# A two-layer decoder trunk on one core: a product moved behind a gather, two hand-overs cut in halves

## The chip, the cores and the metric

The kernel runs on one core of a Trainium2 chip. The core has TensorE (PE; its weight loads are listed as PEld), VectorE (DVE), ScalarE (ACT), GpSimd (POOL) and SyncE (SP), each with its own instruction stream; they meet at semaphores only. The metric is the device time of one launch in microseconds (us).

## The reference, cut to what matters

Two equal layers work on x, 256 tokens by 1024 features, in float32. Each layer has three mixing branches (window attention, gated linear attention, gated DeltaNet) whose merged result is added to x. Then come the two steps that the change touches:

```python
x = x + hierarchical_moe(rmsnorm(x, ffn_norm), ...)   # group top-1, then top-2 of its 8 experts
x = x + sigmoid(rmsnorm(x, ple_norm) @ w_ple_gate) * (p_i @ w_ple)
# one expert: (silu(xb @ w_gate_e[e]) * (xb @ w_up_e[e])) @ w_down_e[e]
# w_gate_e, w_up_e: 32 x 1024 x 512; w_down_e: 32 x 512 x 1024; w_ple: 256 x 1024
```

Each token takes two of 32 experts, and all 32 experts' weights (6 MB each) are read in both layers.

## The kernel before, in words

**Order.** Every engine's order is written out by hand, in one function per engine, inside a loop over the two layers. There is no planner: an engine does what stands next in its function and waits where a wait stands. A wait holds all that is behind it on the same engine.

**Experts.** Four experts form a round, with 32 token places each, so that 128 places fill the partitions. Two rounds are one pass of a hardware loop (`Fori`) whose count, with two other numbers, is read from a planned table into registers (`plan`) just ahead of the loop. A layer has 8 rounds here. A round's weights come as 6 chunks of 4 MB (gate, gate, up, up, down, down), a chunk in 4 transfers, through 4 chunk buffers. SyncE loads chunks 0 to 3 ahead of the stage; chunk n is loaded when chunk n-4 has been used (`s_ex_used`).

**Before the loop.** DVE chooses the experts, finds each token's place and writes the first selection matrix (`select(sel, 0)`, line 1967). PE transposes and gathers with it: `gather` (line 1180, 16 products, in the trace 32 instructions, since each float32 product shows as two) puts the rows of the chosen tokens in PSUM banks 4 and 5. DVE multiplies them by a gain, one bank after the other (`take_gathered`, line 1997), and signals `s_xg`. Beside that PE computes p times w_ple in four groups (`ple_product`, line 1153, two products of 512 columns each), which ACT copies out of PSUM (`take_ple`); the four results are used at the end of the layer. ACT also writes zeros to banks 0 to 3, where the experts' output is summed up, behind its fourth `take_ple`, and signals `s_sums0`; PE waits for that ahead of the loop. The table that DVE plans overflow rounds in lies over w_ple's buffer.

**A round on PE** (`expert_round`): gate products (`expert_in`, line 1198, bank 6), up products (bank 7), the scatter of the round before (`scatter_tile`, line 1186: four products add up into banks 0 to 3), the gather of the next round, transposes of weights and activation, and the down products (line 1236) into banks 4 and 5. ACT copies those to `ye` in one instruction of 1024 columns. Behind the loop the last scatter is done token tile by token tile, DVE adds the sums to x (line 2091) and PE transposes the result for the gate product (line 697). ACT's instructions all have line 1278 and the transposes of x line 691, those of helpers.

The lines that the change touches, and those they call:

Of the kernel before, what the change touches and what calls it, by code (L numbers as in the profile page):

```python
# [30 lines left out]
ACT = mybir.ActivationFunctionType  # L31
AX = mybir.AxisListType

P = 128
D = 1024
SEQ = 256
T = SEQ // P
# [16 lines left out]
CAP = 32  # L54
# [116 lines left out]
def _build(nc, a, ctx):  # L171
# [5 lines left out]
    def signal(name, per=1):  # L177
        return Signal(ctx.enter_context(nc.semaphore(name)), per)
# [122 lines left out]
    def down_slot(n):  # L301
        return expert_slot(n).rearrange("p (j k n) -> p j k n", j=TILES, k=2)
# [200 lines left out]
    s_sel = signal("selection_ready")  # L503
    s_selw = signal("weighted_selection_ready")
    s_ga = signal("gathered")
    s_xg = signal("gathered_taken")
    s_ex_used = signal("expert_chunk_used", CHUNKS)
    s_sig = signal("silu_tanh_ready")
    s_act = signal("act_ready")
# [1 line left out]
    s_swT = signal("weighted_selection_taken")  # L511
    s_hg_p = signal("act_transposed")
    s_hg = signal("act_taken")
    s_ye = signal("expert_out_taken")
    s_scat = signal("scattered")
    s_acc = signal("moe_done", T)
    s_pl_p = signal("ple_transposed")
# [154 lines left out]
    def _(pe):  # L672
# [7 lines left out]
        with pe.Fori(0, L_N) as L:  # L680
# [468 lines left out]
            def ple_product(i, bank):  # L1149

                t, f = divmod(i, 2)
                for k in range(2):
                    last = mm(ps[:, bank, :], pinT[:, k, t * P:(t + 1) * P], w_ple[:, k, f * 512:(f + 1) * 512],  # L1153
                              start=(k == 0), stop=(k == 1))
                last.then_inc(s_pw_p.sem, 1)
# [14 lines left out]
            mm(ps[:, 5, 2 * E:3 * E], table("ones"), chosen[:, 1, :], start=False, stop=True).then_inc(s_pos_p.sem, 1)  # L1170


            pe.wait_ge(s_pw.sem, s_pw.at(L, 2))
            ple_product(3, 7)

            def gather():

                for k in range(KT):
# [2 lines left out]
                                  sel[:, t].rearrange("p j s -> p (j s)"), start=(t == 0), stop=(t == T - 1))  # L1181
                return last

            def scatter_tile(t):
                for f in range(2):
                    last = mm(ps[:, 2 * t + f, :], selwT[:, t * P:(t + 1) * P], ye[:, f * 512:(f + 1) * 512],  # L1186
                              start=False, stop=False, skip_group_check=True)
                return last

            def expert_in(pp, r, up):  # L1190

                bank = 6 + up
                for c in range(2):
                    n = 6 * r + 2 * up + c
                    pe.wait_ge(s_ex[n % 4].sem, 192 * pp + 64 * (n // 4 + 1))
                    for k in range(4):
                        for j in range(TILES):
                            last = mm(ps[CAP * j:CAP * (j + 1), bank, :], xgT[:, 4 * c + k, CAP * j:CAP * (j + 1)],  # L1198
                                      in_slot(n)[:, j, k, :], start=(c + k == 0), stop=(c == 1 and k == 3))
                    last.then_inc(s_ex_used.sem, 1)  # L1200

            def expert_round(pp, gg, r):

                pe.wait_ge(s_xg.sem, gg + L + (r + 1))
                pe.wait_ge(s_swT.sem, gg + (r + 1))
                expert_in(pp, r, 0)

                pe.wait_ge(s_hg.sem, gg + (r + 1))
                expert_in(pp, r, 1)

                pe.wait_ge(s_ye.sem, gg + (r + 1))
                scatter_tile(0)
                scatter_tile(1).then_inc(s_scat.sem, 1)

                pe.wait_ge(s_sel.sem, gg + (r + 1))
                gather().then_inc(s_ga.sem, 1)

                pe.wait_ge(s_selw.sem, gg + (r + 1))
                pe.wait_ge(s_act.sem, gg + (r + 1))
                for t in range(T):  # L1220
                    last = tr(ps[:, 6, t * P:(t + 1) * P], selw[:, t].rearrange("p j s -> p (j s)"), ident)  # L1221
                last.then_inc(s_swT_p.sem, 1)

                for k in range(FT):
                    last = tr(ps[:, 7, k * P:(k + 1) * P], act_h[:, k:FF:FT], ident)
                last.then_inc(s_hg_p.sem, 1)

                pe.wait_ge(s_hg.sem, gg + (r + 2))
                pe.wait_ge(s_xg.sem, gg + L + (r + 2))
                for c in range(2):  # L1230
                    n = 6 * r + 4 + c
                    pe.wait_ge(s_ex[n % 4].sem, 192 * pp + 64 * (n // 4 + 1))
                    for k in range(2):
                        for f in range(2):
                            for j in range(TILES):
                                last = mm(ps[CAP * j:CAP * (j + 1), 4 + f, :],  # L1236
                                          hgT[:, 2 * c + k, CAP * j:CAP * (j + 1)],
                                          down_slot(n)[:, j, k, f * 512:(f + 1) * 512],
                                          start=(c + k == 0), stop=(c == 1 and k == 1))
                    last.then_inc(s_ex_used.sem, 1)  # L1240

            pe.wait_ge(s_pw.sem, s_pw.at(L, 3))
            pe.wait_ge(s_sel0.sem, L + 1)
            gather().then_inc(s_ga0.sem, 1)
            pe.wait_ge(s_pw.sem, s_pw.at(L, 4))
            pe.wait_ge(s_sums0.sem, L + 1)
            pe.wait_ge(s_tbl.sem, L + 1)
            base = plan(pe, L, BEFORE, 0, 4096)
# [4 lines left out]
                for r in range(2):  # L1253
                    expert_round(pp, 2 * pp, r)

            pe.wait_ge(s_ye.sem, 2 * last_pair + 3)
            for t in range(T):
                scatter_tile(t).then_inc(s_acc.sem, 1)

            pe.wait_ge(s_x.sem, s_x.at(L, T + 1))
            transpose_tile(2, x_block, 0)
# [12 lines left out]
    def _(act):  # L1276
        def fn(*args, **kw):
            return nc.scalar.activation(*args, **kw)  # L1278
# [9 lines left out]

        act.sem_inc(s_swT.sem, 1)
        act.sem_inc(s_hg.sem, 1)  # L1290
        act.sem_inc(s_ye.sem, 1)
        act.wait_ge(s_tab0.sem, 16)
        act.wait_ge(s_x0.sem, 16)
        with act.Fori(0, L_N) as L:
# [202 lines left out]
            with act.Fori(0, n_pairs) as g:  # L1497
                pp = base + g
                for r in range(2):
                    gg = 2 * pp  # L1500
                    act.wait_ge(s_ex_used.sem, CHUNKS * pp + (6 * r + 2))
                    fn(sig, ps[:, 6, :], ACT.Tanh, scale=0.5).then_inc(s_sig.sem, 1)
                    act.wait_ge(s_scat.sem, gg + (r + 1))
                    act.wait_ge(s_swT_p.sem, gg + (r + 2))
                    fn(selwT, ps[:, 6, 0:256], ACT.Copy).then_inc(s_swT.sem, 1)
                    act.wait_ge(s_hg_p.sem, gg + (r + 1))
                    fn(hgT.rearrange("p k n -> p (k n)"), ps[:, 7, :], ACT.Copy).then_inc(s_hg.sem, 1)
                    act.wait_ge(s_ex_used.sem, CHUNKS * pp + (6 * r + 6))
                    fn(ye.rearrange("p (f n) -> p f n", f=2), ps[:, 4:6, :], ACT.Copy).then_inc(s_ye.sem, 1)
            table_of(ACT.Sqrt)  # L1510
            rms_of_x(2)
            table_of(ACT.Tanh)
# [12 lines left out]
    def _(dve):  # L1525
# [47 lines left out]
        for L in range(L_N):  # L1573
# [421 lines left out]
            def take_gathered():  # L1995
                for half in range(2):
                    last = tt(xgT[:, 4 * half:4 * half + 4, :], ps[:, 4 + half, :].rearrange("p (k n) -> p k n", k=4),
                              over(col("ffn_norm")[:, 4 * half:4 * half + 4].unsqueeze(2), [P, 4, P]), ALU.mult)
                last.then_inc(s_xg.sem, 1)

            dve.wait_ge(s_ga0.sem, L + 1)
            take_gathered()
# [7 lines left out]
            upto, below = a_, b_  # L2010
            tt(below, upto, over_n, ALU.subtract)
            units_iota = over(iota[:, 0:OVERFLOW].unsqueeze(2), [P, OVERFLOW, E])
            tt(unit_of, over(upto.unsqueeze(1), [P, OVERFLOW, E]), units_iota, ALU.is_gt)
            dve.drain()
            tt(unit_lo, over(below.unsqueeze(1), [P, OVERFLOW, E]), units_iota, ALU.is_gt)
# [129 lines left out]
```

## Time and profile before

| | us |
|---|---|
| median of 3 runs | 1802.03 |
| the three runs | 1791.57, 1802.03, 1802.73 |
| the profiled execution, its own time | 1792.59 |
| its span | 1790.7 |
| PE busy | 1442.9 (81%) |
| weight loads busy | 836.0 (47%) |
| DVE busy | 395.4 (22%) |
| ACT busy | 223.9 (13%) |
| chain that ended last: PE | 55% |
| chain that ended last: DMA, and SyncE's queue | 32%, 10% |

The span goes from the first to the last recorded instruction; its own time has 1.9 us more around it. Layer 0 fills about the first 896 us, layer 1 the rest. Busy time is a sum over the whole run and says nothing of what is waited for; the chain follows the last instruction back from wait to wait. In a timeline, what stands in brackets is how long the engine was idle before the instruction, and what ended it; "issue" means that it was nothing the profile shows.

### The profile page before, as it was taken

What the parts mean: (1) busy time and instruction counts of PE and PEld (TensorE: products, weight loads), DVE (VectorE), ACT (ScalarE), POOL (GpSimd) and SP (SyncE); (2) the same over time, 40 slices, a digit from 0 to 9 for tenths busy, and PEclk for the clock granted to TensorE, in tenths of its full rate; (3) what the DMA queues carried; (4) which work ended last, traced back from release to release, by engine and by line L of the source; (5) the groups of instructions that cost most, each with busy time, mean ns of one, the idle gap of its engine ahead of it and who ended that gap; (6) DMA issues with size and microseconds to landing.
All of it is one profiled execution on the core that took longest, in us unless ns stands there. A gap on an engine that the chain in (4) does not pass through costs nothing.

```text
span 1790.7 us, 19469 instructions
## 1 busy us (share of the span) xinstructions
PE 1442.9 (81%) x7852; PEld 836.0 (47%) x7853; DVE 395.4 (22%) x755; ACT 223.9 (13%) x423; POOL 37.6 (2%) x36
## 2 busy tenths in 40 slices
PE   7999999997757665667899999999976566666668
PEld 6667888853212221222385677887522122212223
DVE  3442514134000000000244325141330000000002
ACT  1221312111000000000212222111200000000002
POOL 0011000000000000000000210000000000000000
PEclk9999999999787787887999999999998788878879
DMA  7332033397999999999452420334889999999992
GB/s 254 119 141 94 1 141 141 101 400 320 420 421 421 421 421 421 421 421 421 174 189 95 141 94 11 137 136 139 363 367 420 420 421 421 421 421 420 421 405 103
DMA packets 98640, 502.44 MB, mean 281 GB/s; under 512 B 7778, under 2 KB 10340, under 8 KB 48148
## 3 DMA queue, kind: packets, MB, share of 16 engines
q1 hardware_dynamic: 98068, 498.79, 69.4%
q0 software_dynamic: 512, 2.81, 0.4%
q8 instruction: 42, 0.69, 0.2%
q14 instruction: 18, 0.15, 0.0%
HBM read 500.53 MB, written 1.05 MB: 280 GB/s over the span
## 4 chain that ended last, share of the span: by engine, by line
PE 55%; DMA 32%; SPq 10%; DVE 1%; issue 1%; ACT 1%; DVEq 0%; ACTq 0%
PE ps L697 12%; DMA work<-in_w_gate_e 10%; DMA work<-in_w_down_e 10%; DMA work<-in_w_up_e 10%; PE ps L1015 9%; SPq L600 9%; PE ps L1198 6%; PE ps L1034 5%; PE ps L718 5%; PE ps L1120 3%; PE ps L1236 2%; PE ps L853 1%; PE ps L865 1%; PE ps L1153 1%; PE ps L1186 1%
## 5 line engine op out<-in xcount | busy, mean ns | idle before, releaser
L1198 PE MATMUL ps<-work 128*32 128x512 f32 x1536 | 261.9, 845 | 185.1 <-DMA work<-in_w_gate_e 92.7
L1278 ACT ACTIVATE work<-ps 128x512 f32<-128x512 f32 (+3 forms) x208 | 109.5, 552 | 1144.6 <-PE ps L1221 398.8
L1198 PEld LDWEIGHTS ps<-work 128*32 128x32 f32 x1536 | 60.0, 147 | 384.2 <-issue 162.7
L697 PE MATMUL ps<-ring,hT 128*128 128x512 f32 (+2 forms) x576 | 220.7, 540 | 3.9 <-DVE hT L1592 3.9
L1015 PE MATMUL ps<-hT,ring 128*128 128x256 f32 x768 | 169.1, 380 | 0.0
L1599 DVE SCALAR_TENSOR_TENSOR work<-work,ps 128x512 f32<-128x512 f32 (+1 forms) x44 | 32.3, 735 | 571.9 <-ACT work L1278 571.9
L697 PEld LDWEIGHTS ps<-ring,hT 128*128 128x128 f32 x576 | 105.6, 196 | 106.4 <-issue 102.6
L1015 PEld LDWEIGHTS ps<-hT,ring 128*128 128x128 f32 x768 | 145.3, 190 | 20.9 <-issue 1.4
L1198 PE MATMUL ps<-ring,work 128*32 128x512 f32 x512 | 87.9, 850 | 73.7 <-DMA ring<-in_w_gate_e 45.8
L1236 PE MATMUL ps<-work 128*32 128x512 f32 x768 | 99.2, 663 | 35.7 <-DMA work<-in_w_down_e 28.9
L1198 PEld LDWEIGHTS ps<-ring,work 128*32 128x32 f32 x512 | 23.5, 149 | 137.8 <-issue 137.8
L1034 PE MATMUL ps<-work,ring 128*128 128x256 f32 x384 | 85.1, 380 | 2.9 <-ACT work L1278 2.9
L718 PE MATMUL ps<-hT,ring 128*128 128x256 f32 x384 | 83.7, 380 | 2.0 <-DMA ring<-in_w_in 1.0
L1034 PEld LDWEIGHTS ps<-work,ring 128*128 128x128 f32 x384 | 72.6, 190 | 13.2 <-issue 3.5
L718 PEld LDWEIGHTS ps<-hT,ring 128*128 128x128 f32 x384 | 72.6, 190 | 12.2 <-DMA ring<-in_w_in 1.2
L1236 PEld LDWEIGHTS ps<-work 128*32 128x32 f32 x768 | 24.9, 119 | 103.8 <-issue 60.4
L1180 PEld LDWEIGHTS ps<-work,h 128*128 128x128 f32 x576 | 67.1, 192 | 8.6 <-issue 8.1
L1186 PE MATMUL ps<-hT,work 128*128 128x512 f32 x144 | 66.6, 605 | 2.3 <-ACT hT L1278 2.3
L2085 DVE SCALAR_TENSOR_TENSOR work<-work,ps 128x512 f32<-128x512 f32 x16 | 11.0, 687 | 258.3 <-PE ps L1198 258.0
L1180 PE MATMUL ps<-work,h 128*128 128x128 f32 x576 | 67.2, 275 | 0.0
L1120 PE MATMUL ps<-ring,work 128*128 128x512 f32 x128 | 55.7, 594 | 2.1 <-issue 2.1
L1186 PEld LDWEIGHTS ps<-hT,work 128*128 128x128 f32 x144 | 25.9, 189 | 44.7 <-issue 40.6
(270 smaller groups left out, 1069.4 us busy)
## 6 DMA issues: line engine op xcount, KB each, us to landing
work<-in_w_gate_e SPq DMA_DIRECT2D x96, 1024.0 KB, 26.3
work<-in_w_up_e SPq DMA_DIRECT2D x96, 1024.0 KB, 26.9
work<-in_w_down_e SPq DMA_DIRECT2D x96, 1024.0 KB, 26.7
ring<-in_w_in SPq DMA_DIRECT2D x26, 2048.0 KB, 8.1
ring<-in_w_up_e SPq DMA_DIRECT2D x32, 1024.0 KB, 25.5
ring<-in_w_gate_e SPq DMA_DIRECT2D x32, 1024.0 KB, 25.1
ring<-in_w_down_e SPq DMA_DIRECT2D x32, 1024.0 KB, 27.2
ring<-in_w_o SPq DMA_DIRECT2D x4, 2048.0 KB, 7.7
```

The costliest lines, as they stand in the source:

```text
L600: sp.dma_start(place[:, j], src).then_inc(s_ex[n % 4].sem, 16)
L697: last = mm(ps[:, bank, at:at + n], hT[:, k, t * P:(t + 1) * P], w[:, k, c0:c0 + n], start=(k == 0), stop=(k == w.shape[1] - 1))
L718: last = mm(ps[:, b, (m % 2) * SEQ:(m % 2 + 1) * SEQ], w[:, k, m * P:(m + 1) * P], hT[:, k, :], start=(k == 0), stop=(k == KT - 1))
L1015: last = mm(ps[:, i, b * SEQ:(b + 1) * SEQ], w[:, k, c0:c0 + P], hT[:, k, :], start=(k == 0), stop=(k == KT - 1))
L1034: last = mm(ps[:, 2 + i, b * SEQ:(b + 1) * SEQ], w[:, k, c0:c0 + P], yT[:, k, :], start=(k == 0), stop=(k == 3))
L1120: last = mm(ps[:, bank, :], mergedT[:, k, t * P:(t + 1) * P], w[:, k, :], start=(k == 0), stop=(k == KT - 1))
L1180: last = mm(ps[:, 4 + k // 4, (k % 4) * P:(k % 4 + 1) * P], h_block(t, k), sel[:, t].rearrange("p j s -> p (j s)"), start=(t == 0), stop=( ...
L1186: last = mm(ps[:, 2 * t + f, :], selwT[:, t * P:(t + 1) * P], ye[:, f * 512:(f + 1) * 512], start=False, stop=False, skip_group_check=True)
L1198: last = mm(ps[CAP * j:CAP * (j + 1), bank, :], xgT[:, 4 * c + k, CAP * j:CAP * (j + 1)], in_slot(n)[:, j, k, :], start=(c + k == 0), stop ...
L1236: last = mm(ps[CAP * j:CAP * (j + 1), 4 + f, :], hgT[:, 2 * c + k, CAP * j:CAP * (j + 1)], down_slot(n)[:, j, k, f * 512:(f + 1) * 512], s ...
L1278: return nc.scalar.activation(*args, **kw)
L1599: return stt(out=out, in0=half_tanh, scalar=1.0, in1=gated, op0=ALU.add, op1=ALU.mult)
```

## The change

Four things are done. (1) The fourth group of p times w_ple, `ple_product(3, 7)`, moves on PE from ahead of the first gather to behind it; the wait for its copy by ACT, ahead of the loop, goes, and DVE gets a wait for the group before it writes over w_ple's buffer. (2) `take_gathered` signals each half (bank) by itself, and PE's first chunk of a round waits for the half it reads. (3) In the second down chunk of every round the products run column half by column half, with a signal when the first half (bank 4) is complete, and ACT copies the halves one by one. (4) The scatter behind the loop runs column half by column half: half 0 of both token tiles, then half 1 of both, each half waiting for its own copy. ACT's function is changed in the expert loop and in the count that it starts `s_ye` with, and nowhere else.

```diff
@@ -503,7 +503,7 @@
     s_sel = signal("selection_ready")
     s_selw = signal("weighted_selection_ready")
     s_ga = signal("gathered")
-    s_xg = signal("gathered_taken")
+    s_xg = signal("gathered_half_taken", 2)
     s_ex_used = signal("expert_chunk_used", CHUNKS)
     s_sig = signal("silu_tanh_ready")
     s_act = signal("act_ready")
@@ -511,7 +511,8 @@
     s_swT = signal("weighted_selection_taken")
     s_hg_p = signal("act_transposed")
     s_hg = signal("act_taken")
-    s_ye = signal("expert_out_taken")
+    s_ye_p = signal("expert_out_first_half")
+    s_ye = signal("expert_out_half_taken", 2)
     s_scat = signal("scattered")
     s_acc = signal("moe_done", T)
     s_pl_p = signal("ple_transposed")
@@ -1170,9 +1171,6 @@
             mm(ps[:, 5, 2 * E:3 * E], table("ones"), chosen[:, 1, :], start=False, stop=True).then_inc(s_pos_p.sem, 1)
 
 
-            pe.wait_ge(s_pw.sem, s_pw.at(L, 2))
-            ple_product(3, 7)
-
             def gather():
 
                 for k in range(KT):
@@ -1181,17 +1179,21 @@
                                   sel[:, t].rearrange("p j s -> p (j s)"), start=(t == 0), stop=(t == T - 1))
                 return last
 
+            def scatter_half(t, f):
+                return mm(ps[:, 2 * t + f, :], selwT[:, t * P:(t + 1) * P], ye[:, f * 512:(f + 1) * 512],
+                          start=False, stop=False, skip_group_check=True)
+
             def scatter_tile(t):
-                for f in range(2):
-                    last = mm(ps[:, 2 * t + f, :], selwT[:, t * P:(t + 1) * P], ye[:, f * 512:(f + 1) * 512],
-                              start=False, stop=False, skip_group_check=True)
-                return last
-
-            def expert_in(pp, r, up):
+                scatter_half(t, 0)
+                return scatter_half(t, 1)
+
+            def expert_in(pp, gg, r, up):
 
                 bank = 6 + up
                 for c in range(2):
                     n = 6 * r + 2 * up + c
+                    if not up:
+                        pe.wait_ge(s_xg.sem, 2 * gg + 2 * L + (2 * r + c + 1))
                     pe.wait_ge(s_ex[n % 4].sem, 192 * pp + 64 * (n // 4 + 1))
                     for k in range(4):
                         for j in range(TILES):
@@ -1201,14 +1203,13 @@
 
             def expert_round(pp, gg, r):
 
-                pe.wait_ge(s_xg.sem, gg + L + (r + 1))
                 pe.wait_ge(s_swT.sem, gg + (r + 1))
-                expert_in(pp, r, 0)
+                expert_in(pp, gg, r, 0)
 
                 pe.wait_ge(s_hg.sem, gg + (r + 1))
-                expert_in(pp, r, 1)
-
-                pe.wait_ge(s_ye.sem, gg + (r + 1))
+                expert_in(pp, gg, r, 1)
+
+                pe.wait_ge(s_ye.sem, 2 * gg + (2 * r + 2))
                 scatter_tile(0)
                 scatter_tile(1).then_inc(s_scat.sem, 1)
 
@@ -1226,23 +1227,28 @@
                 last.then_inc(s_hg_p.sem, 1)
 
                 pe.wait_ge(s_hg.sem, gg + (r + 2))
-                pe.wait_ge(s_xg.sem, gg + L + (r + 2))
+                pe.wait_ge(s_xg.sem, 2 * gg + 2 * L + (2 * r + 4))
                 for c in range(2):
                     n = 6 * r + 4 + c
                     pe.wait_ge(s_ex[n % 4].sem, 192 * pp + 64 * (n // 4 + 1))
-                    for k in range(2):
-                        for f in range(2):
-                            for j in range(TILES):
-                                last = mm(ps[CAP * j:CAP * (j + 1), 4 + f, :],
-                                          hgT[:, 2 * c + k, CAP * j:CAP * (j + 1)],
-                                          down_slot(n)[:, j, k, f * 512:(f + 1) * 512],
-                                          start=(c + k == 0), stop=(c == 1 and k == 1))
+                    order = [(k, f) for k in range(2) for f in range(2)]
+                    if c == 1:
+                        order = [(k, f) for f in range(2) for k in range(2)]
+                    for k, f in order:
+                        for j in range(TILES):
+                            last = mm(ps[CAP * j:CAP * (j + 1), 4 + f, :],
+                                      hgT[:, 2 * c + k, CAP * j:CAP * (j + 1)],
+                                      down_slot(n)[:, j, k, f * 512:(f + 1) * 512],
+                                      start=(c + k == 0), stop=(c == 1 and k == 1))
+                        if (c, k, f) == (1, 1, 0):
+                            last.then_inc(s_ye_p.sem, 1)
                     last.then_inc(s_ex_used.sem, 1)
 
             pe.wait_ge(s_pw.sem, s_pw.at(L, 3))
             pe.wait_ge(s_sel0.sem, L + 1)
             gather().then_inc(s_ga0.sem, 1)
-            pe.wait_ge(s_pw.sem, s_pw.at(L, 4))
+            pe.wait_ge(s_pw.sem, s_pw.at(L, 2))
+            ple_product(3, 7)
             pe.wait_ge(s_sums0.sem, L + 1)
             pe.wait_ge(s_tbl.sem, L + 1)
             base = plan(pe, L, BEFORE, 0, 4096)
@@ -1253,11 +1259,12 @@
                 for r in range(2):
                     expert_round(pp, 2 * pp, r)
 
-            pe.wait_ge(s_ye.sem, 2 * last_pair + 3)
-            for t in range(T):
-                scatter_tile(t).then_inc(s_acc.sem, 1)
-
-
+            for f in range(2):
+                pe.wait_ge(s_ye.sem, 4 * last_pair + (5 + f))
+                for t in range(T):
+                    last = scatter_half(t, f)
+                    if f:
+                        last.then_inc(s_acc.sem, 1)
 
             pe.wait_ge(s_x.sem, s_x.at(L, T + 1))
             transpose_tile(2, x_block, 0)
@@ -1288,7 +1295,7 @@
 
         act.sem_inc(s_swT.sem, 1)
         act.sem_inc(s_hg.sem, 1)
-        act.sem_inc(s_ye.sem, 1)
+        act.sem_inc(s_ye.sem, 2)
         act.wait_ge(s_tab0.sem, 16)
         act.wait_ge(s_x0.sem, 16)
         with act.Fori(0, L_N) as L:
@@ -1505,8 +1512,10 @@
                     fn(selwT, ps[:, 6, 0:256], ACT.Copy).then_inc(s_swT.sem, 1)
                     act.wait_ge(s_hg_p.sem, gg + (r + 1))
                     fn(hgT.rearrange("p k n -> p (k n)"), ps[:, 7, :], ACT.Copy).then_inc(s_hg.sem, 1)
+                    act.wait_ge(s_ye_p.sem, gg + (r + 1))
+                    fn(ye[:, 0:512], ps[:, 4, :], ACT.Copy).then_inc(s_ye.sem, 1)
                     act.wait_ge(s_ex_used.sem, CHUNKS * pp + (6 * r + 6))
-                    fn(ye.rearrange("p (f n) -> p f n", f=2), ps[:, 4:6, :], ACT.Copy).then_inc(s_ye.sem, 1)
+                    fn(ye[:, 512:1024], ps[:, 5, :], ACT.Copy).then_inc(s_ye.sem, 1)
             table_of(ACT.Sqrt)
             rms_of_x(2)
             table_of(ACT.Tanh)
@@ -1996,7 +2005,7 @@
                 for half in range(2):
                     last = tt(xgT[:, 4 * half:4 * half + 4, :], ps[:, 4 + half, :].rearrange("p (k n) -> p k n", k=4),
                               over(col("ffn_norm")[:, 4 * half:4 * half + 4].unsqueeze(2), [P, 4, P]), ALU.mult)
-                last.then_inc(s_xg.sem, 1)
+                    last.then_inc(s_xg.sem, 1)
 
             dve.wait_ge(s_ga0.sem, L + 1)
             take_gathered()
@@ -2010,6 +2019,7 @@
             upto, below = a_, b_
             tt(below, upto, over_n, ALU.subtract)
             units_iota = over(iota[:, 0:OVERFLOW].unsqueeze(2), [P, OVERFLOW, E])
+            dve.wait_ge(s_pw_p.sem, s_pw_p.at(L, 4))
             tt(unit_of, over(upto.unsqueeze(1), [P, OVERFLOW, E]), units_iota, ALU.is_gt)
             dve.drain()
             tt(unit_lo, over(below.unsqueeze(1), [P, OVERFLOW, E]), units_iota, ALU.is_gt)
```

## Rows read from the trace of the kernel before

**Rows 1.** the page, GB/s moved in each of 40 equal slices of the span

```profile
GB/s 254 119 141 94 1 141 141 101 400 320 420 421 421 421 421 421 421 421 421 174 189 95 141 94 11 137 136 139 363 367 420 420 421 421 421 421 420 421 405 103
```

**Rows 2.** the chain of waits over the whole run, parts: start us, us, what

```profile
400.88 1.80 PE ps L1153 x4
...
854.53 3.68 PE ps L1236 x32
859.32 3.70 PE ps L1186 x8
```

**Rows 3.** stretches: length; busy PE, PEld, DVE, ACT, POOL; granted clock, DMA share, GB/s

```profile
400.00:402.00 2.00, 2.00 (x11) 1.37 (x11) 1.01 (x6) 0.57 (x2) 0.00 (x0) 1.00 0.89 373
402.00:404.00 2.00, 2.00 (x16) 1.68 (x15) 1.55 (x10) 1.29 (x2) 0.00 (x0) 1.00 0.08 33
410.00:412.00 2.00, 2.00 (x24) 0.68 (x20) 1.82 (x3) 0.00 (x0) 0.00 (x0) 1.00 0.00 0
412.00:414.00 2.00, 2.00 (x24) 0.62 (x20) 1.74 (x5) 0.00 (x0) 0.00 (x0) 1.00 0.54 98
444.00:448.00 4.00, 2.29 (x12) 0.68 (x16) 0.00 (x0) 0.00 (x0) 0.00 (x0) 0.52 1.01 420
```

**Rows 4.** timeline, layer 0: start us, us, engine, line, operation [idle before <-releaser]

```profile
401.36 0.49 DVE L1967 TENSOR_TENSOR work<-work,tab 128x128 f32<-128x128 f32 x2
...
402.51 3.73 PE L1180 MATMUL ps<-work,h 128*128 128x128 f32 x32
...
402.71 0.60 ACT L1278 ACTIVATE tab<-ps 128x512 f32<-128x512 f32 x1 [2.14 <-PE ps L1153]
...
403.21 1.97 ACT L1278 ACTIVATE ps<-work 128x1024 f32<-128x1024 f32 x2
...
406.28 1.29 DVE L1997 TENSOR_TENSOR work<-ps,cols 128x512 f32<-128x512 f32 x2 [2.15 <-PE ps L1180]
...
408.32 0.16 PEld L1198 LDWEIGHTS ps<-work 128*32 128x32 f32 x8 [2.26 <-issue]
...
409.28 0.68 DVE L2013 TENSOR_TENSOR ring<-ring,tab 128x512 f32<-128x512 f32 x1
...
412.02 2.02 SPq L600 DMA_DIRECT2D work<-in_w_down_e  x4
...
424.49 0.90 DVE L1967 TENSOR_TENSOR work<-work,tab 128x128 f32<-128x128 f32 x4 [2.45 <-issue]
...
434.72 17.06 SPq L600 DMA_DIRECT2D work<-in_w_up_e  x8
```

**Rows 5.** timeline, layer 1, start of the experts

```profile
1291.80 0.50 DVE L1967 TENSOR_TENSOR work<-work,tab 128x128 f32<-128x128 f32 x2
...
1298.54 0.16 PEld L1198 LDWEIGHTS ps<-work 128*32 128x32 f32 x8 [2.04 <-issue]
...
1302.24 2.04 SPq L600 DMA_DIRECT2D work<-in_w_down_e  x4
```

**Rows 6.** timeline of PE, single chunks (x32) behind pauses

```profile
1335.83 4.93 PE L1198 MATMUL ps<-ring,work 128*32 128x512 f32 x32 [6.29 <-DMA ring<-in_w_gate_e]
...
1505.59 5.34 PE L1236 MATMUL ps<-work 128*32 128x512 f32 x32 [2.40 <-DMA work<-in_w_down_e]
...
1595.28 6.61 PE L1198 MATMUL ps<-work 128*32 128x512 f32 x32 [3.50 <-DMA work<-in_w_up_e]
...
1684.97 3.64 PE L1236 MATMUL ps<-work 128*32 128x512 f32 x32 [2.22 <-DMA work<-in_w_down_e]
...
1744.72 5.28 PE L1236 MATMUL ps<-work 128*32 128x512 f32 x32 [2.50 <-DMA work<-in_w_down_e]
```

**Rows 7.** timeline, layer 0, end of the experts

```profile
858.24 1.02 ACT L1278 ACTIVATE hT<-ps 128x1024 f32<-128x1024 f32 x1 [8.72 <-PE ps L1236]
...
859.31 0.30 PEld L1186 LDWEIGHTS ps<-hT,work 128*128 128x128 f32 x2 [2.05 <-ACT hT L1278]
...
861.34 1.22 DVE L2091 TENSOR_TENSOR x<-x,ps 128x1024 f32<-128x1024 f32 x1 [11.83 <-PE ps L1186]
```

## The prediction

> **What bounds the kernel now.** The page's 40 slices come first: in both expert stages, the two long runs of nearly equal figures, the transfers run flat at 420 to 421 GB/s [rows 1]. An expert stage is therefore paid for by its transfers, and PE's own work in it costs nothing as long as that stream does not stop. The reader should next ask where the stream starts, since its length is fixed: from the first load issued behind a stop (412.02 us in layer 0, 1302.24 in layer 1 [rows 4, 5]) to PE's start on the last chunk (854.53 and 1744.72 [rows 2, 6]) are 442.51 and 442.48 us. Two stages, one length to 0.03 us: whatever moves that first load moves the stage's end by as much.
>
> The table of stretches shows the stop itself: transfers are busy at 0.89 in 400 to 402, 0.08 in 402 to 404, 0.00 in 410 to 412, and only 0.54 in 412 to 414 [rows 3]. All four chunk buffers are full by about 402, and SyncE may load chunk 4 only when PE has used chunk 0. So the path of the stage's start is: selection ready, gather, gathered rows taken, PE's 16 products of chunk 0 (32 instructions), load. After the last landing the path is the down products, ACT's copy, the scatter products, x's update and the transposes. The two edges are all that this change can move; it touches both, in both layers.
>
> **Part 1, fourth p times w_ple group behind the gather.** It takes 1.80 us on the chain [rows 2]. DVE's first selection ends at 401.36 + 0.49 = 401.85 [rows 4], while PE is in that group until 402.51 or so, where the gather starts. Without the group the gather can start at about 401.98 (0.13 us for signal and first product, an estimate: from the end of ACT's copy, 858.24 + 1.02, to the weight load at 859.31 are 0.05 [rows 7], and the product comes behind its weights), and lasts 3.73 us [rows 4]: end 405.71 in place of 406.24, a gain of 0.53. In layer 1 the selection ends at 1292.30 [rows 5], so the end is 1296.16.
>
> The group is then done at 405.71 + 1.80 = 407.51 (layer 1: 1297.96). The question is who waits for it. On ACT, in program order, come `take_ple(3, 7)`, which needs it, and then the two copies of zeros that set up the scatter sums, whose signal is `moe_sums_zeroed`. PE waits for that signal ahead of the expert loop, and the change leaves this wait where it is. ACT's rows: copy at 402.71 (0.60), zeros at 403.21, 1.97 for both, end 405.18 [rows 4]. The old group ended at 400.88 + 1.80 = 402.68 [rows 2], so from its end to the signal are 2.50 us. Before, that was ready 1.06 us ahead of the gather's end and cost nothing. Its cover, the gather of 3.7 us, is now ahead of it: the signal comes at 407.51 + 2.50 = 410.01 (layer 1: 1300.46).
>
> Queued behind that wait on PE are the wait for the round plan, three reads of plan values into registers, the loop's entry, the waits of the round and chunk 0. What they take is not shown alone. PE's weight loader was idle 2.26 us before chunk 0 in layer 0 and 2.04 in layer 1, put down to issue [rows 4, 5], with all semaphores but that of the gathered rows ready at its start. The rows were taken at 406.28 + 1.29 = 407.57, 0.75 us before 408.32. So the entry costs 0.75 to 2.26 us. DVE's loop entry, with two such reads, left it idle for 2.45 us to issue [rows 4]; PE's own full figure is the nearest row and I take 2.0. By the Trainium skill, Advanced Engine Details and Errata, section Control Flow Timing, a compare-and-branch is about 0.11 us; if that were the whole entry, the sum below would be 1.9 us less per layer, but no row here splits the entry. First products therefore at 412.0 instead of 408.32, **+3.7 us** (bounds 410.8 to 412.3: +2.4 to +4.0); layer 1 at 1302.5 instead of 1298.54, **+3.9**.
>
> PE is then idle from 407.5 to 412.0, 4.5 us; before it was 2.1. What that does, the stage's own chunks show: after 2.22 us of idleness one ran in 3.64 us, after 2.40 one took 5.34, after 3.50 one 6.61 and after 6.29 one 4.93 [rows 6]. The granted clock behind a long pause is 0.52 (444 to 448 [rows 3]): half, 1.2 GHz. Of gate and up chunks behind such pauses there are 56, the first and the last at 445.71 and 1724.82, with pauses of 3.38 to 6.40 us; 3.50 and 6.29 are those of the slowest and the fastest of them [rows 6], and none ran in 3.64. Chunk 0 went at full speed before (408.32 to the load at 412.02). So it loses 1.3 to 3.0 us, and I take the commonest length, 5.34: **+1.7**, nothing being the lower bound. The later chunks at half clock cost nothing: chunk 8's load goes out at 434.72 [rows 4], while the chunks 4 to 7 keep the transfers busy for some 40 us from 413.
>
> **Part 2, gathered rows signalled by halves.** Chunk 0 may start after one of DVE's two multiplications, 0.65 us earlier (half of 1.29). It is worth 0 here: PE stands at the zeroed sums until 410.0, and the rows are taken by 405.8 + 1.3 = 407.1. One more register sum and wait per chunk on PE lie beside transfers. DVE's new wait, before the overflow plan, is for the same group: DVE came to that place at 409.28 [rows 4], the group is done at 407.5, so 0; if it came late, only chunk 11's load and the next selections stand behind it.
>
> **Part 3, last down products, copy and last scatter by halves.** The last chunk's products took 3.64 us, in 3.68 on the chain [rows 2]. Now bank 4 is complete halfway, ACT copies 512 columns (0.60 [rows 4]) while bank 5 is filled, and at 858.22 PE goes on with the first half of both scatters; before it waited for the 1.02 us copy until 859.32 [rows 7]. ACT copies the second half by 858.84, two scatter products (0.93 each, 3.70/4 [rows 2]) are done at 860.1, so nobody waits. But token tile 0 is complete after three products, not two: DVE's update, at 861.34 before, 2.02 us behind the scatter's start [rows 7], comes at 858.22 + 2.02 + 0.93 = 861.17. The transposes then wait for DVE and no longer for PE's queue. Gain 0.2, with their loads pulled forward as now: **-0.2** in each layer, bounded by -1.1 (the copy's whole share) and +0.9 (PE leaves its loop late, so that the scatter starts no earlier, and one product more is ahead). In the other rounds the same edits lie beside transfers: two copies cost ACT 0.2 us more than one, on an engine 13% busy.
>
> **Sum.** Layer 0: +3.7 + 1.7 - 0.2 = 5.2; layer 1: +3.9 + 1.7 - 0.2 = 5.4; together +10.6 us. The profiled execution took 1792.6, so 1803.2. The runs shown lie at two levels, 1791.6 and 1802.0 to 1802.7; the median is the upper, 9.4 above the profiled one. Against it I predict 1802.0 + 10.6, about **1812 us**, 0.6% slower. A change shows here from about 1% (18 us) on.
>
> **Rivals.** (a) The gain meant: gather 0.53 earlier, chunk 0 on its first half, no cost from the sums; -0.53 to -1.2 at the start and -0.2 at the end, twice: -1.5 to -2.8, 1799 to 1800.5. For it speaks only that the zeroed sums were never waited for before; against it stands the order on ACT and PE. A small version of it, in which the start loses 2.5 but the last down chunk of layer 1 (5.28 us at half clock [rows 6], 3.64 in layer 0) comes out at full clock, ends near no change. 7%.
> (b) The wait is there, but the entry to the loop is over quickly, or the clock does not fall: 2 x (2.4 + 0 - 0.2) = 4.4 up to 2 x (3.8 - 0.2) = 7.2; 1806 to 1809. For it: the registers may be read sooner than PE's idle row says. Against: the 56 chunks. 18%.
> (c) Slower by over 1%: the stream stops a second time, because the clock stays at half behind the longer pause. Place: from chunk 0's use to chunk 4's, which lets chunk 8 be loaded; that stretch of PE (chunks 1 to 3, scatter, gather, chunk 4) takes 434.72 - 412.02 = 22.7 us now, all at full clock, and the chunks 4 to 7 cover 40. Wholly at half clock it would take nearly twice that, up to 44, a second stop of up to 4 us; chunk 0 itself would take 6.6 (+3.0 instead of +1.7). Price per layer: 5.3 + 1.3 + up to 4 = 10.6, together 21, 1823. It decides from the point where chunk 4 is used over 40 us behind chunk 0. Against it: no chunk in the rows needed the 7.3 us that 16 products at half clock throughout would take (6.61 is the most), so the clock came back within each one of them. 8%.
> My forecast, +8 to +14, has 67%.
>
> **Range and chances.** Forecast and (b) reach from 1806 to 1816 against the upper level; if the runs fall at the lower level, the forecast gives 1800 to 1807. The range is 1798 to 1818: what it leaves out is (a) and part of (b) at the lower level, and (c). Faster by over 1% has no mechanism but chance, 2%; slower by over 1%, (c) and a difference of levels, 10%; within, 88%.
>
> **What would show it.** In the changed kernel's timeline: gather 0.5 us earlier; PE idle for some 4.5 us before chunk 0, released when ACT's zeros end (near 410.0); chunk 0 in over 4.9 us at granted clock 0.5; the first load of the stage at about 417.4 in place of 412.0; 442.5 us from there to the last chunk, unchanged; DVE's update of x 0.2 us nearer to that chunk's start. If PE starts chunk 0 by 408 the forecast is wrong at the sums; if the load comes at 414 to 415, at the entry or the clock; if the 442.5 changes, at the claim that only the edges count.

## The result, and the profile after

The changed kernel takes 1812.53 us (median of 6 runs, 1809.05 to 1813.66) against 1801.18 us before (6 runs, 1791.57 to 1802.73): a ratio of 1.0067, 95% interval 1.0046 to 1.0089. It is slower by about 0.7%, or 12 us. The prediction said 1812.0, 0.6% slower, in a range of 1798 to 1818. The profiled execution has a span of 1811.0 us against 1790.7; those 20.3 us are more than the change costs, and the part that isn't its own is told below.

The page of the changed kernel, its span and what it moved in 40 slices, shows the same flat stretches at 421 GB/s as before ([rows 1]), and clearly lower figures where the stages begin (270 and 312 in place of 320 and 367; a slice is 0.5 us longer here):

```profile
span 1811.0 us, 19535 instructions
...
GB/s 252 117 140 94 1 140 140 107 390 270 420 421 421 421 421 421 421 421 421 175 189 94 140 93 3 140 137 141 355 312 420 421 421 421 421 421 421 421 406 111
```

Layer 0's start, from the changed kernel's timeline (start us, us, engine, line, operation, then idle before and its releaser). DVE's selection ended at 404.87:

```profile
405.02 3.81 PE L1178 MATMUL ps<-work,h 128*128 128x128 f32 x32 [1.12 <-DVE work L1976]
...
408.66 1.88 PE L1154 MATMUL ps<-ring,pinT 128*128 128x512 f32 x4
408.86 1.29 DVE L2006 TENSOR_TENSOR work<-ps,cols 128x512 f32<-128x512 f32 x2 [1.71 <-PE ps L1178]
...
410.58 0.60 ACT L1285 ACTIVATE tab<-ps 128x512 f32<-128x512 f32 x1 [7.00 <-PE ps L1154]
...
411.08 1.97 ACT L1285 ACTIVATE ps<-work 128x1024 f32<-128x1024 f32 x2
...
416.10 0.21 PEld L1200 LDWEIGHTS ps<-work 128*32 128x32 f32 x8 [6.39 <-issue]
416.11 9.31 PE L1200 MATMUL ps<-work 128*32 128x512 f32 x64 [5.57 <-issue]
...
422.05 2.08 SPq L601 DMA_DIRECT2D work<-in_w_down_e  x4
```

Read it against [rows 4]. The gather starts 0.15 us behind the selection (0.66 before), and the moved product follows it directly. ACT's copy waits for the product, and its zeros end at 413.05, 8.18 us behind the selection, where they ended at 3.33 before. PE then stands idle for 5.57 us. The chain of waits names what holds it, ACT's zeros and after them "issue", a stretch in which the profile shows nothing that PE waits for; the experiments below find PE's own reads in it:

```profile
412.11 0.94 ACT ps L1285
413.05 3.06 issue
416.11 9.29 PE ps L1200 x61
```

Granted clock (the third figure from the right) in stretches of 2 us of the changed kernel; PE's busy time is the second figure:

```profile
410.00:412.00 2.00, 0.54 (x2) 0.00 (x0) 1.63 (x13) 1.42 (x2) 0.00 (x0) 1.00 0.00 0
412.00:414.00 2.00, 0.00 (x0) 0.00 (x0) 1.85 (x3) 1.16 (x3) 0.00 (x0) 0.96 0.00 0
414.00:416.00 2.00, 0.00 (x0) 0.00 (x0) 1.78 (x5) 0.00 (x0) 0.00 (x0) 0.50 0.00 0
...
418.00:420.00 2.00, 2.00 (x16) 0.42 (x11) 1.93 (x2) 0.00 (x0) 0.00 (x0) 0.50 0.03 8
420.00:422.00 2.00, 2.00 (x20) 0.57 (x16) 1.55 (x10) 0.00 (x0) 0.00 (x0) 0.83 0.00 0
422.00:424.00 2.00, 2.00 (x24) 0.54 (x20) 1.85 (x3) 0.00 (x0) 0.00 (x0) 1.00 0.56 106
```

The clock goes to half (1.2 GHz) in the pause and stays there for most of chunk 0, which takes 5.94 us up to the load that it releases, in place of 3.70. Layer 1 repeats it ([rows 5]; the selection ended at 1306.03):

```profile
1312.24 1.97 ACT L1285 ACTIVATE ps<-work 128x1024 f32<-128x1024 f32 x2
...
1317.06 9.39 PE L1200 MATMUL ps<-work 128*32 128x512 f32 x64 [5.35 <-issue]
...
1323.09 4.25 SPq L601 DMA_DIRECT2D work<-in_w_down_e  x6
```

At the end of the stage, layer 0 ([rows 7]): ACT's first half lies beside the down products, PE goes from these straight into the scatter, and DVE's update comes 2.81 us behind the scatter's start on the chain (869.76), not 2.02:

```profile
864.51 5.25 PE L1239 MATMUL ps<-work 128*32 128x512 f32 x32 [2.54 <-DMA work<-in_w_down_e]
...
868.12 0.60 ACT L1285 ACTIVATE hT<-ps 128x512 f32<-128x512 f32 x1 [10.03 <-PE ps L1239]
...
869.69 3.70 PE L1183 MATMUL ps<-hT,work 128*128 128x512 f32 x8
869.84 0.60 ACT L1285 ACTIVATE hT<-ps 128x512 f32<-128x512 f32 x1 [1.12 <-PE ps L1239]
...
872.57 1.22 DVE L2101 TENSOR_TENSOR x<-x,ps 128x1024 f32<-128x1024 f32 x1 [14.49 <-PE ps L1183]
...
876.02 7.13 PE L698 MATMUL ps<-ring,hT 128*128 128x512 f32 x16 [1.01 <-DVE hT L1601]
```

Measured from fixed points, since the stretches ahead of the change differ from run to run, in us:

| stretch | before, layers 0 / 1 | changed |
|---|---|---|
| selection's end to zeros' end | 3.33 / 3.32 | 8.18 / 8.18 |
| zeros' end to chunk 0 | 3.14 / 2.93 | 3.06 / 2.85 |
| chunk 0's start to the first load | 3.70 / 3.69 | 5.94 / 6.03 |
| selection's end to the first load | 10.17 / 9.94 | 17.18 / 17.06 |
| first load to the last chunk's start | 442.51 / 442.48 | 442.46 / 442.30 |
| last chunk's start to the gate product | 10.38 / 12.03 | 11.51 / 11.59 |
| of that, the chunk's own products | 3.64 / 5.28 | 5.25 / 5.34 |
| the rest | 6.74 / 6.75 | 6.26 / 6.25 |

The starts cost 7.01 + 7.12, the ends give back 0.48 + 0.50, the long stretch gives 0.2: 12.9 us, and the interval of the ratio is 8 to 16 us. The other 7.4 us between the two profiled executions are clock: the last chunk of layer 0 fell at half clock this time (+1.6), and the rest lies in the mixing stages, whose code is the same: 3.0 us ahead of layer 0's experts and 2.6 between the layers. Summed in stretches of 5 us (length times one minus the granted clock), the clock fell short there by 3.4 us more in each than it did before.

### The profile page after: what moved, and what is told of

Read it like the earlier page. It is cut to its first block, busy times and chain, and to the rows that moved or that the text cites. A ratio compares the mean times of both kernels' runs of the same rounds, so it can differ in the third digit from the quotient of the medians.

```text
span 1811.0 us, 19535 instructions
## 1 busy us (share of the span) xinstructions
PE 1451.8 (80%) x7852; PEld 842.5 (47%) x7853; DVE 395.8 (22%) x755; ACT 226.5 (13%) x439; POOL 37.7 (2%) x36
## 3 DMA queue, kind: packets, MB, share of 16 engines
q0 software_dynamic: 512, 2.81, 0.4%
## 4 chain that ended last, share of the span: by engine, by line
PE 54%; DMA 32%; SPq 9%; DVE 2%; issue 1%; ACT 1%; ACTq 0%; DVEq 0%
PE ps L698 12%; DMA work<-in_w_down_e 12%; DMA work<-in_w_gate_e 12%; PE ps L1016 9%; SPq L601 9%; DMA work<-in_w_up_e 9%; PE ps L1200 6%; PE ps L719 5%; PE ps L1035 5%; PE ps L1121 3%; PE ps L1239 2%; PE ps L854 1%; PE ps L1154 1%; PE ps L866 1%; PE ps L870 1%
## 5 line engine op out<-in xcount | busy, mean ns | idle before, releaser
L1200 PE MATMUL ps<-ring,work 128*32 128x512 f32 x512 | 91.6, 882 | 77.7 <-DMA ring<-in_w_gate_e 50.9
L2006 DVE TENSOR_TENSOR work<-ps,cols 128x512 f32<-128x512 f32 x36 | 23.2, 686 | 106.8 <-PE ps L1178 106.8
```

## The experiments

Theory 1 was the prediction's: PE waits for the zeroed sums, then enters its loop, then runs chunk 0 at half clock. Theory 2: the halves, with their signals and waits in all rounds, cost the time. Theory 3: the move costs its own 1.8 us. Each ratio is to runs of the kernel before on the same chip: 1801.18 us for the changed kernel, 1796.71 for the first four experiments, 1799.57 for the second four. Times of different groups are compared by their ratios only.

| kernel | zeros' end | chunk 0 | first load | us, ratio (95%) |
|---|---|---|---|---|
| before | 3.33 / 3.32 | 6.47 / 6.25 | 10.17 / 9.94 | |
| changed | 8.18 / 8.18 | 11.24 / 11.03 | 17.18 / 17.06 | 1812.53, 1.0067 (1.0046 to 1.0089) |
| move only | 9.81 / 8.17 | 12.90 / 11.02 | 19.17 / 17.00 | 1813.73, 1.0095 (1.0066 to 1.0124) |
| halves only | 3.32 / 3.31 | 6.45 / 6.22 | 11.85 / 9.92 | 1793.06, 0.9983 (0.9965 to 1.0) |
| zeros first | 0.58 / 0.58 | 5.60 / 5.61 | 9.31 / 9.31 | 1796.49, 1.0002 (0.9985 to 1.002) |
| zeros and reads first | 0.58 / 0.58 | 6.93 / 6.98 | 10.64 / 10.68 | 1795.53, 1.0 (0.998 to 1.002) |
| two reads first | 8.59 / 8.66 | 9.87 / 9.95 | 16.52 / 16.49 | 1807.6, 1.0048 (1.0025 to 1.007) |
| pause filled | 8.18 / 8.17 | 11.21 / 11.02 | 14.91 / 14.72 | 1802.82, 1.0021 (1.0009 to 1.0034) |
| zeros first, product not moved | 0.56 / 0.58 | 5.48 / 5.55 | 9.18 / 9.25 | 1794.85, 0.9973 (0.9959 to 0.9986) |
| the same with two reads | 0.56 / 0.59 | 5.25 / 5.27 | 8.95 / 8.97 | 1792.86, 0.9952 (0.9939 to 0.9965) |

Columns 2 to 4 are us behind the selection's end, layers 0 / 1, from each kernel's timeline.

**The move alone.**

```diff
-            pe.wait_ge(s_pw.sem, s_pw.at(L, 2))
-            ple_product(3, 7)
...
             gather().then_inc(s_ga0.sem, 1)
-            pe.wait_ge(s_pw.sem, s_pw.at(L, 4))
+            pe.wait_ge(s_pw.sem, s_pw.at(L, 2))
+            ple_product(3, 7)
...
+            dve.wait_ge(s_pw_p.sem, s_pw_p.at(L, 4))
```

> Only the product is moved; gathered rows, down products, copy and last scatter stay whole. Theory 1 (PE stands at the zeroed sums, whose copies on ACT now come behind the moved product, then enters its loop and runs chunk 0 at half clock): the whole loss is here and no gain at the end; first load of the expert stage 7.0 us later behind the selection's end than before in each layer (17.2 instead of 10.2), no change at the end of the stage: ratio to before 1.007 to 1.008, some 1814 us. Theory 2 (the loss comes from the halves: signals, waits with register sums, split copies in every round): this one within 0.2% of before. Theory 3 (the move costs only its 1.8 us between gather and chunk 0): first load 1.5 to 2 us later, ratio 1.002.

Its timeline, the gather in layer 0, then in layer 1 the weight loader at chunk 0, idle for 6.18 us, and the load behind it:

```profile
404.13 5.44 PE L1178 MATMUL ps<-work,h 128*128 128x128 f32 x32 [1.12 <-DVE work L1966]
...
1318.59 0.21 PEld L1196 LDWEIGHTS ps<-work 128*32 128x32 f32 x8 [6.18 <-issue]
...
1324.57 1.99 SPq L600 DMA_DIRECT2D work<-in_w_down_e  x4
```

The whole loss is in this one edit: the layer's start is the changed kernel's to 0.1 us, and the ratio, 1.0095, is no smaller than that of the changed kernel. Theories 2 and 3 fall. Layer 0 is 2 us worse still: 1.6 of them because here the gather itself ran mostly at half clock (5.44 us instead of 3.81), 0.3 because chunk 0 took 6.27 us.

**The halves alone.** The changed kernel with the product and its two waits on PE back in their old places, and without DVE's new wait.

> The product stays ahead of the gather; only the halves (gathered rows, last down products, copy, last scatter). Theory 1: no loss; 0.44 us gained at the end of each layer and 0 to 0.65 at the start of each (PE's loop entry or the gathered rows, whichever is later, decides), ratio 0.9988 to 1.000. Theory 2: the loss of the changed kernel, ratio 1.006. Theory 3: as theory 1.

Its chunk 0 in both layers and the loads, then layer 0's gate product:

```profile
406.71 0.16 PEld L1203 LDWEIGHTS ps<-work 128*32 128x32 f32 x8 [2.25 <-issue]
...
412.11 5.26 SPq L601 DMA_DIRECT2D work<-in_w_down_e  x8
...
1298.58 0.16 PEld L1203 LDWEIGHTS ps<-work 128*32 128x32 f32 x8 [2.02 <-issue]
...
1302.28 5.25 SPq L601 DMA_DIRECT2D work<-in_w_down_e  x8
...
864.69 5.84 PE L698 MATMUL ps<-ring,hT 128*128 128x512 f32 x13 [1.01 <-DVE hT L1603]
```

Chunk 0 starts at 6.45 and 6.22 us, as before to 0.03: the first half of the gathered rows, signalled 0.65 us earlier, moved nothing. The end is 9.90 us with a chunk of 3.64, where it was 10.38: 0.48 gained. In layer 0 chunk 0 ran partly at half clock, 5.40 us, behind a pause of 2.06 us; in the kernel before, one of 2.08 us had left the clock full.

**Zeros first.** The changed kernel with ACT's zeros ahead of `take_ple(3, 7)`, whose signal now counts into that for which PE's up products wait.

```diff
-            take_ple(3, 7)
             act.wait_ge(s_x.sem, s_x.at(L, 2))
             act.wait_ge(s_init.sem, L + 1)
...
             last.then_inc(s_sums0.sem, 1)
+            take_ple(3, 7, s_hg)
...
+                hg = gg + L
...
-                pe.wait_ge(s_hg.sem, gg + (r + 1))
+                pe.wait_ge(s_hg.sem, hg + (r + 1))
```

> The changed kernel, with ACT's two copies of zeros ahead of its fourth take_ple; PE's first up products, which reuse that bank, are held by the copy's signal. Theory 1: the wait for the sums is gone, PE enters its loop while it still has products queued, chunk 0 starts 7.5 us behind the selection's end (changed kernel 11.2, before 6.5) and runs in 3.7 us at full clock; first load about 11.2 us behind the selection's end; with 0.44 gained at each end, ratio to before 1.000 to 1.001. Theory 2: as the changed kernel, 1.006. Theory 3: 1.002 (then the changed kernel would not have lost more either, so already unlikely).

The moved product, chunk 0 and the first load:

```profile
411.97 1.88 PE L1154 MATMUL ps<-ring,pinT 128*128 128x512 f32 x4
...
413.78 4.50 PE L1200 MATMUL ps<-work 128*32 128x512 f32 x40
...
417.49 0.82 SPq L601 DMA_DIRECT2D work<-in_w_down_e  x2
```

The pause is gone, and so is the loss: chunk 0 follows the moved product at once, 5.6 us earlier than in the changed kernel and at full clock, and the load comes 7.8 us earlier. The expectation was too high by 1.9 us: I had PE's entry (2.3 us) begin when its weight loads were done. But DVE had the table that PE reads written 2.2 to 2.5 us behind the selection, and an entry of 3 us ends before 5.6 only if PE's sequencer begins it then, while the gather (to 3.96) is still running, and goes through it beside gather and product.

**Zeros and reads first.** As the one before, with PE's three reads of plan values between gather and product.

> As the one before, and PE reads the three plan values ahead of the moved product, under the gather. Theory 1: chunk 0 starts right behind the product, 5.8 us behind the selection's end, 0.7 earlier than before; first load 9.5 us behind it; ratio to before 0.998 to 0.9995, the best of the four, if the reads are most of the entry. If the loop's entry itself is what takes the time, no better than the one before. Theory 2: 1.006.

DVE's write of the plan table, the moved product and chunk 0's first weight load, layer 0:

```profile
404.96 0.16 DVE L2001 CAST tbl<-ring 1x3 int32<-1x3 f32 x1
...
407.90 1.98 PE L1154 MATMUL ps<-ring,pinT 128*128 128x512 f32 x4 [1.06 <-issue]
...
409.81 0.16 PEld L1200 LDWEIGHTS ps<-work 128*32 128x32 f32 x8 [0.76 <-issue]
```

This missed: chunk 0 starts 1.3 us later, not earlier. The product now waits 1.06 us for the reads, which end 5.02 us behind the selection, 2.78 us behind the table (2.24). No loop is entered between the two, so it shows where most of the entry's time is: in the three reads.

**Two reads first, on the changed kernel.** Wait for the plan table and two reads ahead of the product, the wait for the sums and the third read behind it.

> The changed kernel, with two of PE's three reads of plan values ahead of the moved product; the wait for the sums and the third read stay behind it. Chunk 0 follows the signal of the sums by 3.1 and 2.9 us in every kernel so far. If the reads are what takes that time (0.9 us each, as the 0.9 us by which the product came late in the kernel with all three ahead of it lets expect), chunk 0 starts 1.2 to 1.3 us behind the signal, some 9.6 us behind the selection's end instead of 11.2, still at half clock: first load at about 15.5, ratio to before 1.005. If the loop's entry takes the time, chunk 0 still follows by 2.5 us or more.

Product, ACT's zeros, chunk 0, load:

```profile
409.05 1.98 PE L1154 MATMUL ps<-ring,pinT 128*128 128x512 f32 x4 [0.17 <-issue]
...
411.55 1.97 ACT L1285 ACTIVATE ps<-work 128x1024 f32<-128x1024 f32 x2
...
414.80 10.02 PE L1200 MATMUL ps<-work 128*32 128x512 f32 x64 [3.77 <-issue]
...
421.45 3.77 SPq L601 DMA_DIRECT2D work<-in_w_down_e  x5
```

Chunk 0 follows the zeros' end by 1.28 us (1.29 in layer 1) instead of 3.06: two reads are 1.8 us, one is 0.9, and what is left of the entry is about 0.4. Chunk 0 itself came 0.3 us later than expected, since the product waited for the two reads (4.12 us behind the selection instead of 3.79) and the zeros behind it. The load came later by another 0.7, because chunk 0 was slower still (6.65 us): the pause was shorter, 3.77 us, and more of the half clock fell into the chunk. In both kernels the granted clock stood at about half from 414 to 420 us; chunk 0 began at 414.80 here and at 416.11 in the changed kernel.

**The pause filled.** The changed kernel with six products behind the moved one; their result is not used.

```diff
             ple_product(3, 7)
+            for _ in range(3):
+                for k in range(2):
+                    mm(ps[:, 6, :], ident, h[:, k, 0:512], start=(k == 0), stop=(k == 1))
```

> The changed kernel, with six more products of 512 columns (5.4 us, their result is not used) on PE behind the moved one, into the bank of the gate products. If the pause is what makes chunk 0 slow, its start stays at 11.0 to 11.3 us behind the selection's end and it takes 3.7 instead of 5.9 to 6.0 us: first load at about 14.9 instead of 17.1, ratio to before 1.004 to 1.005. If chunk 0 is slow for another reason (fresh loop code, its waits), it still takes 5.9.

The fill, chunk 0 and the load in layer 0:

```profile
411.09 5.31 PE L1254 MATMUL ps<-h,tab 128*128 128x512 f32 x12
...
416.79 7.07 PE L1200 MATMUL ps<-work 128*32 128x512 f32 x64 [0.39 <-issue]
...
420.49 1.29 SPq L601 DMA_DIRECT2D work<-in_w_down_e  x3
```

The start of chunk 0 stays where it was (11.21) and its length falls from 5.94 to 3.70 us: the pause costs 2.24 and 2.33 us in the two layers through the clock alone. Useless products make the kernel faster: 1.0021 of the kernel before the change instead of 1.0067, and the intervals don't meet. Its two last chunks also ran at full clock in the profiled execution, so not all of the difference is the start's.

**Zeros first with the product in its old place.** The kernel with the halves alone, and ACT's order as in the edit above.

> The product stays ahead of the gather, halves as in the changed kernel, and ACT's zeros come ahead of its fourth take_ple. If PE's start of chunk 0 was held by the signal of the sums already in the kernel before (signal at 3.3 us behind the selection, plus 3.1), it now goes with the plan table (2.3) plus about 3: chunk 0 at 5.3 to 5.5 instead of 6.4, first load at 9.1, ratio 0.997 to 0.999. If the kernel before was held by the gathered rows, or by a sequencer that starts its entry only behind the gather, chunk 0 stays at 6.4 and the ratio is that of the halves alone, 0.998.

Chunk 0's first weight load and the first load of the stage, layer 0:

```profile
409.52 0.16 PEld L1203 LDWEIGHTS ps<-work 128*32 128x32 f32 x8 [1.29 <-issue]
...
413.22 5.28 SPq L601 DMA_DIRECT2D work<-in_w_down_e  x8
```

Chunk 0 starts at 5.48 and 5.55 us, 0.97 and 0.67 earlier than with the halves alone, from which only ACT's order differs, and the signal that guards the up products' bank. So the zeroed sums held PE before the change as well. And the move is worth nothing even with the zeros out of the way: with the product moved chunk 0 started at 5.60 and 5.61 us (zeros first), no earlier than here.

**The same with two reads instead of three.**

```diff
-            last_pair = plan(pe, L, LAST, FIRST_PAIRS - 1, 4096)
...
-                pe.wait_ge(s_ye.sem, 4 * last_pair + (5 + f))
+                pe.wait_ge(s_ye.sem, 4 * (base + n_pairs) + (1 + f))
```

> As the one before, and PE computes its last pair's number from the two other plan values instead of reading it: one read less, 0.9 us. Then the first half of the gathered rows decides (gather end 4.4 + 0.7): chunk 0 at 5.1 to 5.2 us, first load at 8.8, 0.2 to 0.3 us per layer better than the one before, ratio 0.996 to 0.999; the best kernel of this study if the theory holds. If reads are cheap, no change against the one before.

DVE's two multiplications, chunk 0, load:

```profile
408.24 1.29 DVE L2007 TENSOR_TENSOR work<-ps,cols 128x512 f32<-128x512 f32 x2 [2.15 <-PE ps L1181]
...
409.07 7.07 PE L1203 MATMUL ps<-work 128*32 128x512 f32 x64 [0.87 <-DVE work L2007]
...
412.77 2.06 SPq L601 DMA_DIRECT2D work<-in_w_down_e  x4
```

PE now starts 0.2 us behind the first of DVE's two (408.24 + 0.65, half of 1.29), so the signal by halves is at last worth something. At 0.9952 of the kernel before the change (0.9939 to 0.9965) it has the lowest ratio of all, and is faster than both kernels of the case; from the one with three reads (0.9959 to 0.9986) the intervals do not part it, only the start of the stage does, 0.23 and 0.28 us. Its profiled execution has a span of 1792.0 us.

## Why the prediction was right

**What bounds the stage.** Right: from the first load to the last chunk are 442.3 to 442.5 us in the changed kernel too, so the edges' shifts went through to the end one for one.

**The signal of the sums.** Right to 0.02 us: 8.16 us behind the selection forecast, 8.18 measured, and shown by experiments: the move alone brings the loss, the order on ACT alone takes it away with the product moved, and starts chunk 0 earlier than before with the product not moved.

**The entry to the loop.** Mis-sized, and misread. I took 2.0 us out of 0.75 to 2.26; it is 2.85 to 3.14 in every kernel in which PE stood at the sums with all three reads behind them. The upper bound was wrong in kind: PEld's idle row counts from its last load (406.06), while the sequencer had begun at the signal (405.18). The same error hid that the sums were already deciding before the change. The sentence that their signal was ready 1.06 us ahead of the gather's end "and cost nothing" is false. The rows of the kernel before could not tell: chunk 0 came 3.14 and 2.93 us behind the signal and 0.75 and 0.53 behind the gathered rows, one pattern in both. In the changed kernel the first pair stays (3.06, 2.85) and the second goes to 5.96 and 5.74, and with the zeros ahead of the copy chunk 0 starts earlier; the rows decided nothing. The start moved by +4.77 and +4.78, where +3.7 and +3.9 was forecast: a delay of a signal that already decides passes through whole (8.18 - 3.33 = 4.85), while the forecast took off the 1.1 us (3.14 - 2.0) that it held to be slack.

The control-flow figure of the Trainium skill (Advanced Engine Details and Errata, Control Flow Timing: about 0.11 us for a compare-and-branch) bears on the rest of the entry only. That rest is about 0.4 us (1.28 less one read of 0.9) for the branch, several register sums and waits together; the trace does not split those, and does not contradict the figure.

**The clock.** Right in kind, mis-sized: +1.7 forecast, +2.24 and +2.34 measured, inside the bounds of 1.3 to 3.0. The filled pause shows that it is the pause.

**The halves at the start.** Right, worth nothing while PE stands at the sums. With the sums out of the way and two reads, they are what decides.

**The end.** -0.2 forecast, -0.48 and -0.50 measured, inside the bounds. The scatter's first product follows the down products with no gap, and the transposes follow DVE 0.12 us quicker than they did behind the scatter.

**The sum.** +10.6 forecast; by stretches 12.9, by the ratio 12. Two undersized terms at the start (together 2 x 1.6) were partly met by one at the end (2 x 0.3). That the median fell on 1812.5 is luck to within those 2 us, and the base it was added to is luck too: the prediction took three runs for two levels and chose the upper, 1802.0. The 29 runs of the same kernel on one chip fill the range from 1787.8 to 1802.7 us, with a median of 1796.71; in the comparison with the changed kernel it was 1801.18.

**The rivals.** (a), a gain, fell with the move alone: the gather did start 0.5 us earlier, and nothing came of it. Chunk 0 on its first half exists only with the zeros first and two reads. (b) asked for a quick entry or a steady clock, and neither was so. (c), a second stop of the stream, did not happen: the clock was back within chunk 0 (0.83 in 420 to 422), and the 442.5 us held.

## What to carry to other kernels

Follow a moved step's result to every engine, and then what stands behind its consumer: the cost here was two copies of zeros that need nothing of the moved product and only stood behind its copy. An engine's idle row does not say when its sequencer came to a wait; to find the signal that decides, subtract each candidate's time from the start in kernels in which the candidates move apart, and look for the one with a constant remainder. Two layers of one kernel are not enough, as the pairs 3.14 / 2.93 and 0.75 / 0.53 show. And before work is moved off a path, ask what else it covers, the clock included.

## What the runs showed of the hardware

A read of a value of the plan table into a register of PE took about 0.9 us (1.78 us for two, 3.06 against 1.28; 2.78 for three from the table's write), so the three ahead of a hardware loop take 2.7, not much less than a gather of 16 products (3.8). PE makes these reads while products queued before them still run: with zeros first they cost nothing behind gather and product.

PE's clock is not a matter of the kernel alone. A pause of 2.08 us before chunk 0 left it full in the kernel before (3.70 us for the chunk), and one of 2.06 us did not in that with the halves alone (5.40). The last chunk of a stage ran in 3.64 us in 7 of the 20 profiled stages, behind pauses of 1.11 to 1.74 us, and in 5.25 to 5.34 us in 13, behind pauses of 2.14 to 2.54 us; but one behind 2.22 us ran in 3.64 ([rows 6]), so the pause alone doesn't tell. The stretch of 190 to 220 us, the same code in all kernels, was granted 1.00 in the kernel before and 0.89 in the changed one (in all ten profiled executions, 1.00 in four and 0.89 in six), and the second was 3.2 us later at its end; the runs of the unchanged kernel reach from 1787.8 to 1802.7 us. That stretch in the kernel before, then in the changed one:

```profile
190.00:220.00 30.00, 26.95 (x205) 23.05 (x204) 21.71 (x29) 7.80 (x40) 0.00 (x0) 1.00 0.01 1
...
190.00:220.00 30.00, 26.94 (x190) 22.66 (x189) 19.68 (x28) 7.74 (x40) 0.00 (x0) 0.89 0.01 1
```

Differences of a few us per run are therefore better read between fixed points of a stage than from whole times. With zeros first the stage starts are 0.9 and 0.6 us shorter than before and the ends 0.5 each, yet that kernel's ratio is 1.0002. The 2.5 us expected lie just inside its interval (0.9985 is 2.7 us), and in its profiled execution both last chunks ran at half clock (5.34 us) where one did before; how much is clock in other stages wasn't settled.
